# Filling a four-slot weight ring with 1 MB transfers of two pieces instead of 512 KB transfers of one

## The chip, the cores and the metric

The kernel runs on one core of one Trainium2 chip. The metric is the device time of one execution in microseconds (us), the median of several runs. The core has TensorE (matrix products), VectorE, ScalarE and GpSimd (elementwise work), SyncE (which here only issues transfers) and 16 DMA engines that move data between HBM and the on-chip memory.

## The reference, cut to what matters

Two transformer blocks on 256 tokens of width 1024, all in float32. The first block has a mixing layer (two kinds of attention), a cross attention to 256 memory rows, and a mixture of 16 experts (MoE), each computed for every token:

```
for e in range(N_EXPERTS):                    # 16
    hidden = silu(t @ w_gate[e]) * (t @ w_up[e])      # 1024 x 256 each
    y = y + gate[:, e:e + 1] * (hidden @ w_down[e])   # 256 x 1024
```

The second block has two layers, each with a Fourier part, an mLSTM part, an attention part and a squared-ReLU MLP (1024 x 4096 and back), modulated by `silu(c) @ w_mod[l]` with `w_mod` of 1024 x 6144 for each layer. Every weight is used once, so the kernel reads 446 pieces of 512 KB from HBM in the order of use.

## The kernel before

**Pieces and ring.** The weights are packed on the host as `w_stream[446][128][1024]` in float32: a piece has 4 KB in each of 128 partitions. On the chip `ring` has four slots of a piece (`RING = 4`), and `wh` and `wl` have four slots each too. Piece n lies in slot n % 4 of all three.

**What happens to a piece.** SyncE issues its transfer into `ring` (L361 for the first four, L369 in a loop, L373 for the last two). ScalarE waits for the landing and for TensorE to have begun piece n - 3 (`piece_used`), and rounds it to the high part `wh` (`hi_part`, L408). VectorE subtracts and writes the low part `wl` (`lo_part`, L1475) and counts `w_lo`. TensorE waits for `w_lo` to reach n + 1 and multiplies: high by high, high by low and low by high, all on L876. SyncE refills slot n % 4 with piece n + 4 once `w_lo` has reached n + 1:

```
for s in range(RING):
    sp.wait_ge(S("w_lo"), i * RING + (s + 1 - RING))
    sp.dma_start(ring[:, s, :], w_stream[i * RING + s]).then_inc(S(f"piece_in{s}"), 16)
```

**Order on the engines.** ScalarE and VectorE run their programs in order; the splits stand among the other work by hand, each `AHEAD = 3` pieces ahead of TensorE's use. So a split can stand behind other work of its engine, and other work behind a split.

**The MoE stage.** Pieces 66 to 257 are the MoE's, 192 of them, in 8 turns of 24 pieces (`TURN`, two experts a turn). An expert has 12 steps: gate0, mod, gate1, mod, up0, mod, up1, mod, mod, down0, mod, down1. The six "mod" pieces are those of `w_mod`, with four matmuls of 512 columns each; a gate, up or down piece has 24 of 256 columns. At each step ScalarE and VectorE first split the piece three steps on. VectorE's other work stands behind that split: after step "gate1" it multiplies the gate by the routing weight (L1750), after "up1" it forms the hidden values and their low part (L1755, L1757), with ScalarE's part (L614, L617) between; after steps 8, 19 and 23 of a turn it transposes and adds one modulation result (`modulation`, L1737 and L1740).

**The other stages.** Before the MoE come the projections and attentions of the first block (65 pieces), after it the two layers of 94 pieces each. There a dense piece has 24 matmuls of 256 columns, or of 512 in the first layer of the second block.

Of the kernel before, what the change touches and what calls it, by code (L numbers as in the profile page):

```python
# [22 lines left out]
P = 128  # L23
# [16 lines left out]
RING = 4  # L40
PIECE = 1024
# [18 lines left out]
N_PIECES = S_L + NL * LAYER_PIECES  # L60
# [65 lines left out]
def normed(name):  # L126

    if name in V_N:
        return "u_v", V_AT[name] + V_N[name]
    if name == "fin1":  # L130
        return "fin1_tile", KT
    return "norm_out", OUT_NORMS.index(name) + 1
# [70 lines left out]
def build(nc, w_stream, table_in, small_in, x_in, mem_in, ctx_in, out):  # L203
    with ExitStack() as stack:
        sems = {}

        def S(name):
            if name not in sems:
                sems[name] = stack.enter_context(nc.semaphore(name))
            return sems[name]  # L210
# [5 lines left out]
        def at(name, shape, off, dtype=F32):  # L216
            n = int(np.prod(shape[1:]))
            return nc.alloc_sbuf_tensor_at(name, list(shape), dtype, offset=base + 4 * off)

        def take(n):  # L220
            top[0] += n
            return top[0] - n
# [22 lines left out]
        ring = at("ring", [P, RING, PIECE], take(RING * PIECE))  # L245
# [109 lines left out]
        @block.sync  # L355
        def _(sp):
            for t in range(4):
                sp.dma_start(res[:, 2 * t:2 * t + 2, LAT], x_in[:, 2 * t:2 * t + 2, :]).then_inc(S(f"x_in{t}"), 16)
            sp.dma_start(table[:, 0:N_EARLY], table_in[:, 0:N_EARLY]).then_inc(S("early_in"), 16)
            for s in range(RING):  # L360
                sp.dma_start(ring[:, s, :], w_stream[s]).then_inc(S(f"piece_in{s}"), 16)  # L361
            sp.dma_start(table[:, N_EARLY:], table_in[:, N_EARLY:]).then_inc(S("table_in"), 16)
            sp.dma_start(res[:, :, CTX], mem_in).then_inc(S("mem_in"), 16)
            sp.dma_start(lw[:, :], small_in[0]).then_inc(S("lw_in0"), 16)
            with sp.Fori(1, N_PIECES // RING) as i:
                for s in range(RING):

                    sp.wait_ge(S("w_lo"), i * RING + (s + 1 - RING))
                    sp.dma_start(ring[:, s, :], w_stream[i * RING + s]).then_inc(S(f"piece_in{s}"), 16)  # L369
            for s in range(N_PIECES % RING):  # L370
                n = N_PIECES // RING * RING + s
                sp.wait_ge(S("w_lo"), n + 1 - RING)
                sp.dma_start(ring[:, s, :], w_stream[n]).then_inc(S(f"piece_in{s}"), 16)  # L373
            sp.wait_ge(S("norm_out"), normed("fin2")[1])
            sp.dma_start(out, res[:, :, LAT]).then_inc(S("stored"), 16)
            sp.wait_ge(S("stored"), 16)
# [22 lines left out]
        def _(act):  # L399
# [1 line left out]
            hi_at = [0]  # L401

            def hi_part(s, landed, used):
                act.wait_ge(S(f"piece_in{s}"), landed)
                if used is not None:

                    act.wait_ge(S("piece_used"), used)
                act.activation(wh[:, s, :], ring[:, s, :], ACT.Copy).then_inc(S("w_hi"), 1)  # L408

            def split(to):  # L410

                while hi_at[0] <= min(to, N_PIECES - 1):
                    n = hi_at[0]
                    hi_part(n % RING, 16 * (n // RING + 1), n - 3 if n >= RING else None)
                    hi_at[0] += 1

            def split_turn(i, per, base, lo, hi):

                for j in range(lo, hi + 1):
                    n = base + j  # L420
                    hi_part(n % RING, i * (4 * per) + 16 * (n // RING + 1), i * per + (n - 3))
# [218 lines left out]
            for l in range(NL):  # L640
                cols = lin_cols(l)
                n = cols.stop - cols.start
# [1433 lines left out]
def pack(inputs):  # L2076
    f = {k: np.asarray(v) for k, v in inputs.items()}
# [61 lines left out]
        for half in range(2):  # L2139
            slots += fm(f["w_up_2"][l], half * FF // 2, (half + 1) * FF // 2) + list(wd[half])  # L2140
    stream = np.stack(slots)
    assert stream.shape == (N_PIECES, P, PIECE), stream.shape

    table = np.zeros((P, N_COLS), np.float32)

# [7 lines left out]
    p = np.arange(P)  # L2153
# [84 lines left out]
```

## Time and profile before

| | |
|---|---|
| median of 3 runs | 1906.58 us (1900.94 to 1911.39) |
| span of the profiled execution | 1907.9 us |
| TensorE matmul busy | 1756.0 us, 92% |
| VectorE busy | 1065.6 us, 56% |
| ScalarE busy | 917.4 us, 48% |
| moved by the DMA engines | 242.39 MB, mean 127 GB/s |
| chain that ended last | TensorE 72%, VectorE 12%, ScalarE 6%, DMA 5%, issue 4% |

The profile is of one execution; its only own time is the span, 1.3 us above the median of the runs. "Busy" is the time in which an engine had an instruction under way; matmuls are pipelined, so a busy TensorE is not one at its peak. The chain that ended last is followed back from the last instruction, at each step to what released it. "DMA share" is the mean busy share of the 16 DMA engines, and "to landing" is the time from the issue of a transfer to its last semaphore increment.

### The profile page before, as it was taken

The numbers are of one execution on the slowest core, as the hardware profiler recorded it, in microseconds if no ns is written. First come the engines' busy times: TensorE is split into PE (matmuls) and PEld (weight loads), VectorE is DVE, ScalarE is ACT, GpSimd is POOL, SyncE is SP. The second block draws the span as 40 slices with busy tenths as digits, with TensorE's granted clock in tenths as the row PEclk, the third lists the DMA queues.
The fourth block names the chain that finished last, engine by engine and source line by source line (L and its number), as shares of the span: only waits on it lengthen the run. The fifth ranks groups of instructions, "written<-read, shape, count | busy, mean of one in ns | idle before, by whom it ended". The sixth has DMA issues, their size and how long they took to land.

```text
span 1907.9 us, 27992 instructions
## 1 busy us (share of the span) xinstructions
PE 1756.0 (92%) x10050; PEld 1434.1 (75%) x10050; DVE 1065.6 (56%) x1646; ACT 917.4 (48%) x1397; POOL 19.3 (1%) x38
## 2 busy tenths in 40 slices
PE   6999979799999998699899989999998898989997
PEld 6976468788888887477543668888886795579997
DVE  5534364577777778692376453333334955555454
ACT  5534344456666666534456254224422454547462
POOL 0000000000000000000020000000000001000000
PEclk9999689899999999799988989999999999789999
DMA  7632022277778887123000222223222240025552
GB/s 259 203 103 89 0 89 94 95 240 261 267 269 267 269 266 270 36 91 120 15 1 1 75 69 97 96 93 96 91 99 77 89 155 0 1 97 190 173 188 90
DMA packets 68307, 242.39 MB, mean 127 GB/s; under 512 B 7312, under 2 KB 10512, under 8 KB 68112
## 3 DMA queue, kind: packets, MB, share of 16 engines
q1 hardware_dynamic: 67824, 239.71, 37.8%
q0 software_dynamic: 416, 1.77, 0.3%
q8 instruction: 45, 0.74, 0.2%
q14 instruction: 22, 0.18, 0.0%
HBM read 240.40 MB, written 1.05 MB: 127 GB/s over the span
## 4 chain that ended last, share of the span: by engine, by line
PE 72%; DVE 12%; ACT 6%; DMA 5%; issue 4%; DVEq 0%; SPq 0%; ACTq 0%
PE bank L876 71%; DMA ring<-in_w_stream 5%; DVE wl L1475 3%; ACT wh L408 2%; DVE uv L1515 1%; DVE sq L1493 1%; DVE sq L1551 1%; DVE small L1542 1%; PE bank L1034 1%; ACT sq L436 1%; DVE turned L1737 0%; ACT rstd L446 0%; ACT sq L772 0%; DVE eg L1755 0%; ACT rstd L448 0%
## 5 line engine op out<-in xcount | busy, mean ns | idle before, releaser
L1475 DVE TENSOR_TENSOR wl<-ring,wh 128x1024 fp32r<-128x1024 f32 x446 | 538.7, 1224 | 342.9 <-ACT wh L408 331.6
L876 PE MATMUL bank<-uh,wh 128*128 128x256 f32 (+3 forms) x1840 | 589.8, 321 | 43.5 <-DVE ul L1504 21.7
L408 ACT ACTIVATE wh<-ring 128x1024 fp32r<-128x1024 f32 x446 | 465.0, 1054 | 329.3 <-PE bank L876 284.9
L876 PE MATMUL bank<-ul,wh 128*128 128x256 f32 (+3 forms) x1840 | 584.7, 318 | 0.0
L876 PE MATMUL bank<-uh,wl 128*128 128x256 f32 (+3 forms) x1840 | 583.6, 317 | 0.0
L876 PEld LDWEIGHTS bank<-uh,wh 128*128 128x128 f32 (+1 forms) x1840 | 350.7, 191 | 88.4 <-issue 48.0
L876 PEld LDWEIGHTS bank<-ul,wh 128*128 128x128 f32 (+1 forms) x1840 | 351.2, 191 | 28.3
L876 PEld LDWEIGHTS bank<-uh,wl 128*128 128x128 f32 (+1 forms) x1840 | 350.7, 191 | 26.5
L876 PE MATMUL bank<-hh,wh 128*128 128x512 f32 (+1 forms) x512 | 172.7, 337 | 0.8
L876 PE MATMUL bank<-hl,wh 128*128 128x512 f32 (+1 forms) x512 | 172.1, 336 | 0.0
L876 PE MATMUL bank<-hh,wl 128*128 128x512 f32 (+1 forms) x512 | 172.1, 336 | 0.0
L2023 DVE TENSOR_TENSOR hl<-sq,hh 128x512 f32 (+1 forms) x64 | 35.8, 559 | 136.4 <-ACT hh L835 136.4
L876 PEld LDWEIGHTS bank<-hh,wh 128*128 128x128 f32 x512 | 97.2, 190 | 12.0 <-issue 2.0
L876 PEld LDWEIGHTS bank<-hl,wh 128*128 128x128 f32 x512 | 97.2, 190 | 10.0
L876 PEld LDWEIGHTS bank<-hh,wl 128*128 128x128 f32 x512 | 97.2, 190 | 9.9
L830 ACT ACTIVATE sq<-bank 128x512 f32<-128x512 f32 (+1 forms) x64 | 31.3, 489 | 113.9 <-PE bank L876 113.9
L876 PE MATMUL bank<-hidh,wh 128*128 128x256 f32 x256 | 74.9, 292 | 8.4 <-DVE hidl L1757 7.4
L876 PE MATMUL bank<-sq,table 128*128 128x256 f32 (+3 forms) x64 | 34.3, 653 | 51.2 <-DVE sq L1493 40.1
L876 PE MATMUL bank<-wh,cparts 128*68 128x512 f32 x192 | 75.5, 393 | 0.8 <-DVE modv L1740 0.8
L876 PE MATMUL bank<-wl,cparts 128*68 128x512 f32 x192 | 75.5, 393 | 0.0
L876 PE MATMUL bank<-hidh,wl 128*128 128x256 f32 x256 | 72.4, 283 | 0.0
L876 PE MATMUL bank<-hidl,wh 128*128 128x256 f32 x256 | 72.4, 283 | 0.0
(240 smaller groups left out, 2041.1 us busy)
## 6 DMA issues: line engine op xcount, KB each, us to landing
ring<-in_w_stream SPq DMA_DIRECT2D x446, 512.0 KB, 3.9
table<-in_table SPq DMA_DIRECT2D x1, 1849.5 KB, 12.5
res<-in_x SPq DMA_DIRECT2D x4, 256.0 KB, 3.8
res<-in_mem SPq DMA_DIRECT2D x1, 1024.0 KB, 14.7
res<-in_ctx POOLq DMA_DIRECT2D x1, 1024.0 KB, 6.2
out_dram<-res SPq DMA_DIRECT2D x1, 1024.0 KB, 4.8
lw<-in_small SPq DMA_DIRECT2D x1, 704.0 KB, 15.7
lw<-in_small POOLq DMA_DIRECT2D x1, 704.0 KB, 4.3
```

Source lines behind the costliest of these rows:

```text
L408: act.activation(wh[:, s, :], ring[:, s, :], ACT.Copy).then_inc(S("w_hi"), 1)
L436: act.activation(dst, src, ACT.Square).then_inc(S("norm_sq"), 1)
L830: act.activation(r, bank[(b0 + j) % 4][:, 0:n], ACT.Relu).then_inc(S("job_emptied_act"), 1)
L876: ins = pe.matmul(*operands, **flags)
L1034: last = pe.transpose(bank[6][:, to * P:(to + 1) * P], prob[i % 2][:, j * P:(j + 1) * P], ident)
L1475: tt(wl[:, s, :], ring[:, s, :], wh[:, s, :].bitcast(F32), ALU.subtract).then_inc(S("w_lo"), 1)
L1493: tt(sq[0:p, 3, 0:n], sq[0:p, 3, 0:n], sq[0:p, t % 2, 0:n], ALU.add).then_inc(S("norm_add"), 1)
L1515: last = stt(o, src, g, r, ALU.mult, ALU.mult)
L1542: dve.tensor_reduce(smv(i, 0, 0, g), b, AX_X, ALU.max, negate=True).then_inc(S("sm_max"), 1)
L1551: last = ts(p, p, smv(i, 1, k), None, ALU.mult)
L2023: tt(hl[:, d, 0:n].rearrange("p a b -> p (a b)"), sq[:, 2 + j % 2, 0:n], hh[:, d, 0:n].rearrange("p a b -> p (a b)").bitcast(F32), ALU.sub ...
```

## The change

A transfer moves two pieces. On the host the stream becomes `[223][128][2][1024]`, so that the two pieces of a pair lie beside each other, 8 KB in each partition. SyncE fills slots 0 and 1, or 2 and 3, with one 1 MB transfer, and for that waits until the low part of the second of the two pieces that lay there is done. ScalarE waits for the pair's semaphore ahead of either piece. The work of splitting, its order and all matmuls are as before; so are the four slots.

```diff
-            for s in range(RING):
-                sp.dma_start(ring[:, s, :], w_stream[s]).then_inc(S(f"piece_in{s}"), 16)
+            for p in range(RING // 2):
+                sp.dma_start(ring[:, 2 * p:2 * p + 2, :], w_stream[p]).then_inc(S(f"pieces_in{p}"), 16)
...
             with sp.Fori(1, N_PIECES // RING) as i:
-                for s in range(RING):
-
-                    sp.wait_ge(S("w_lo"), i * RING + (s + 1 - RING))
-                    sp.dma_start(ring[:, s, :], w_stream[i * RING + s]).then_inc(S(f"piece_in{s}"), 16)
-            for s in range(N_PIECES % RING):
-                n = N_PIECES // RING * RING + s
-                sp.wait_ge(S("w_lo"), n + 1 - RING)
-                sp.dma_start(ring[:, s, :], w_stream[n]).then_inc(S(f"piece_in{s}"), 16)
+                for p in range(RING // 2):
+
+                    sp.wait_ge(S("w_lo"), i * RING + (2 * p + 2 - RING))
+                    sp.dma_start(ring[:, 2 * p:2 * p + 2, :], w_stream[i * (RING // 2) + p]).then_inc(S(f"pieces_in{p}"), 16)
+            for p in range(N_PIECES % RING // 2):
+                n = N_PIECES // RING * RING + 2 * p
+                sp.wait_ge(S("w_lo"), n + 2 - RING)
+                sp.dma_start(ring[:, 2 * p:2 * p + 2, :], w_stream[n // 2]).then_inc(S(f"pieces_in{p}"), 16)
...
             def hi_part(s, landed, used):
-                act.wait_ge(S(f"piece_in{s}"), landed)
+                act.wait_ge(S(f"pieces_in{s // 2}"), landed)
...
     stream = np.stack(slots)
-    assert stream.shape == (N_PIECES, P, PIECE), stream.shape
+    stream = np.ascontiguousarray(stream.reshape(N_PIECES // 2, 2, P, PIECE).transpose(0, 2, 1, 3))
+    assert stream.shape == (N_PIECES // 2, P, 2, PIECE), stream.shape
```

## Rows read from the trace of the kernel before

**Rows 1.** The page: engines' busy time, and the chain that ended last.

```profile
PE 1756.0 (92%) x10050; PEld 1434.1 (75%) x10050; DVE 1065.6 (56%) x1646; ACT 917.4 (48%) x1397; POOL 19.3 (1%) x38
...
PE bank L876 71%; DMA ring<-in_w_stream 5%; DVE wl L1475 3%; ACT wh L408 2%; DVE uv L1515 1%; DVE sq L1493 1%; DVE sq L1551 1%; DVE small L1542 1%; PE bank L1034 1%; ACT sq L436 1%; DVE turned L1737 0%; ACT rstd L446 0%; ACT sq L772 0%; DVE eg L1755 0%; ACT rstd L448 0%
```

**Rows 2.** Stretches: length, busy time of each engine, granted clock, DMA share, GB/s.

```profile
50.00:96.00 46.00, 44.69 (x379) 44.28 (x377) 27.04 (x36) 25.49 (x37) 1.04 (x1) 1.00 0.63 207
180.00:280.00 100.00, 83.91 (x374) 55.78 (x372) 43.01 (x69) 39.04 (x64) 0.00 (x0) 0.80 0.16 48
390.00:765.00 375.00, 359.43 (x2618) 319.94 (x2616) 291.34 (x378) 231.00 (x237) 0.00 (x0) 1.00 0.79 265
1470.00:1530.00 60.00, 50.33 (x265) 41.05 (x264) 52.82 (x94) 27.29 (x44) 0.00 (x0) 0.92 0.24 79
```

**Rows 3.** Waits (total, times, longest): 381 to 762, 0 to 381, SyncE's queue.

```profile
ACT wh L408 <- DMA ring<-in_w_stream: 39.1, 56, 2.6
...
ACT L408 <- DMA ring<-in_w_stream: 10.1, 7, 1.7
...
ACT wh L408 <- DMA ring<-in_w_stream: 4.9, 3, 1.9
...
SPq L369 <- DVE wl L1475: 1583.4, 440, 164.0
```

**Rows 4.** The chain of work from 540 to 640: start, length, what.

```profile
by line: DMA ring<-in_w_stream 33.8%; issue 17.0%; DVE wl L1475 16.3%; PE bank L876 13.5%; ACT wh L408 8.5%; DVE turned L1737 2.7%; DVE modv L1740 1.9%; DVE eg L1755 1.3%; ACT eg L614 1.2%; ACT L614 1.1%; DVE eg L1750 1.1%; DVEq L1740 0.5%;
...
599.91 1.24 DVE wl L1475
...
601.31 4.47 DMA ring<-in_w_stream
...
605.88 1.07 ACT wh L408
606.97 1.23 DVE wl L1475
```

**Rows 5.** Timeline of VectorE in the MoE: start, length.

```profile
382.58 1.22 DVE L1475 TENSOR_TENSOR wl<-ring,wh 128x1024 fp32r<-128x1024 f32 x1 [12.12 <-ACT wh L408]
...
563.06 1.23 DVE L1475 TENSOR_TENSOR wl<-ring,wh 128x1024 fp32r<-128x1024 f32 x1 [0.25 <-ACT wh L408]
564.20 0.70 DVE L1737 STREAM_TRANSPOSE turned<-bank 32x512 f32<-32x512 f32 x1
565.04 0.67 DVE L1740 TENSOR_TENSOR modv<-turned 32x8 f32 x4
565.83 4.63 DVE L1475 TENSOR_TENSOR wl<-ring,wh 128x1024 fp32r<-128x1024 f32 x4
...
754.26 4.63 DVE L1475 TENSOR_TENSOR wl<-ring,wh 128x1024 fp32r<-128x1024 f32 x4
```

**Rows 6.** Stretch of one turn of the MoE, columns as in rows 2.

```profile
522.00:569.00 47.00, 46.06 (x338) 41.10 (x337) 36.53 (x48) 29.45 (x31) 0.00 (x0) 1.00 0.78 268
```

**Rows 7.** The page's DMA issues: the store at the end.

```profile
out_dram<-res SPq DMA_DIRECT2D x1, 1024.0 KB, 4.8
```

**Rows 8.** The ring tile in 381 to 762, 1115 to 1465, 1700 to 1908.

```profile
L369 SPq DMA_DIRECT2D ring<-in_w_stream x192: 332/333/333, 384.0 to 759.1; - x192
...
DMA to landing us min/median/max: 3.4/4.5/5.8
...
L369 SPq DMA_DIRECT2D ring<-in_w_stream x64: 332/333/333, 1121.9 to 1463.6; - x64
...
DMA to landing us min/median/max: 3.3/3.4/4.0
...
L408 ACT ACTIVATE wh<-ring x62: 1039/1047/1060, 1704.0 to 1885.7; 128x1024 fp32r<-128x1024 f32 x62
```

**Rows 9.** A stretch near the start, the DMA queue full, columns as in rows 2.

```profile
14.00:16.00 2.00, 0.00 (x0) 0.00 (x0) 1.48 (x2) 2.00 (x3) 0.00 (x0) 1.00 0.99 422
```

**Rows 10.** Timeline of ScalarE: piece 4, and a table load in the MoE.

```profile
30.58 1.06 ACT L408 ACTIVATE wh<-ring 128x1024 fp32r<-128x1024 f32 x1 [6.21 <-PE bank L876]
...
570.80 1.28 ACT L408 ACT_TABLE_LOAD   x1 [1.68 <-DMA ring<-in_w_stream]
```

## What I predicted before the change was run

> **What bounds the kernel now.** I read the page first, then the stages, then the chain of waits inside the one stage where the weight stream matters. The page gives TensorE 92% busy and a chain that is 71% TensorE matmuls, but 5% of it is the transfer of weight pieces [rows 1]; the reader should ask where those 5% lie. The table of stretches answers: only one stage moves 265 GB/s, from 390 to 765 us, the mixture of experts (MoE); elsewhere, the loads at the start aside, it is 48 to 207 [rows 2]. The waits of ScalarE for a landed piece add up to 39.1 + 10.1 us between 381 and 762 us and to 4.9 us before it; after 762 us the list has none [rows 3]. So the MoE is the only place where the stream is near the limit, and there the chain is a ring loop: in the 100 us from 540 on the transfers hold 33.8% of it, the splits by ScalarE and VectorE 24.8%, TensorE 13.5% [rows 4].
>
> One loop can be read off the chain [rows 4]: VectorE ends the low part, 0.16 us later SyncE's transfer starts, it takes 4.47 us, ScalarE starts 0.10 us after it, 1.07 us of high part, then after 0.02 us 1.23 us of low part, and the slot is free again. That is 7.05 us for one slot, that is for four pieces of progress. The stage makes four pieces in 7.91 us: the low part of piece 69 ends at 382.58 + 1.22 = 383.8, that of piece 257 (the last of the MoE) at 754.26 + 1.23 = 755.5, so 371.7 us for 47 loops of four [rows 5]. TensorE needs 46.06 us of each 47 for one turn of 24 pieces, 7.68 us per loop [rows 6]. Before, then, TensorE and the ring are both close to binding, with some 0.8 us of room in the ring loop.
>
> **The change, part by part.** *The wait of SyncE.* A pair of slots is refilled only when the second of its pieces has its low part. For the first piece this is later than now; for the second it is the same. Nothing else that matters stands behind SyncE's wait in its queue until the store of the end, and there are 223 ring issues for 446. An issue takes 0.33 us [rows 8] of a queue that waited 1583 us in all [rows 3], so what the fewer issues save is hidden behind that wait: nothing.
>
> *The landing.* ScalarE's high part of the first piece now waits for both. A lone 512 KB transfer takes 3.4 us from issue to landing (the median of the 64 in the stage from 1115 to 1465 us) [rows 8]. The second 512 KB cost bytes over rate: where the queue was full, the engines moved 422 GB/s [rows 9], which makes 1.2 us. Dearer bounds: the MoE's 265 GB/s at a busy share of 0.79 is 335 GB/s when busy, 1.6 us [rows 2]; the lone 1 MB store took 4.8 us in all, 1.4 more than 3.4 [rows 7]. I take 1.3, nearer to the full queue since a 1 MB transfer is one: a landing of 4.7 us, between 4.6 and 5.0. In the MoE now the median is 4.5 where a lone one is 3.4, because several transfers are in flight [rows 8]; if the pairs crowd each other as much, 5.8 is the far bound.
>
> *The splits.* The work is the same, but both low parts now lie inside one loop. Back to back they start 1.13 us apart (four in 4.63 us, 1.23 the last) [rows 5]. The loop of a pair: 0.16 + 4.7 + 0.10 + 1.07 + 0.02 + 1.23 + 1.13 = 8.41 us, and it too is worth four pieces, since there are two pairs. Now 7.91, of which 7.68 are TensorE's: the pair's loop is longer than either and becomes the bound.
>
> *VectorE's other work in the loop.* In program order the gate products, the hidden low part and the first modulation of a turn stand behind the second piece of a pair, after the release; the second and third modulation (after steps 19 and 23) stand behind pieces 22 and 26, which are first pieces. There a transposition and four small sums come between the two low parts: from 563.06 to 565.83, so 2.77 us apart for 1.13, 1.64 more [rows 5]. Both fall into the same pair of slots (22 and 26 are four apart), the one that the last MoE piece is in too. Eight turns have 16 of them; the last lies behind piece 257, so 15 count: 24.6 us. I count them in full, as nothing hides them. The other pair of slots has slack for the rest. The load of ScalarE's table, 1.28 us ahead of piece 3 of a turn [rows 10], comes while VectorE is at the modulation after piece 2, and is hidden by it; without that cover it would delay the second low part by some 1.2 us in each of seven turns, 8 us.
>
> *The sum.* From 383.8 us: 47 loops of 8.41 are 395.3, and 24.6 of modulations, so 803.7 for the low part that ended at 755.5: +48.2 us. With a landing of 4.6 it is +43, with 5.0 +62, with 5.8 +100.
>
> *What is late next.* TensorE starts each piece behind its low part and idles some 7 us a turn. The waits for "piece used" then come early and stop nothing.
>
> *The other stages.* The dense ones have TensorE at 2.8 to 3 us a piece or more: 62 pieces of the last stage are split from 1704.0 to 1885.7 us, 11.9 us for four, against a loop of 8.4 [rows 8]; the first stage moves 207 GB/s, 2.5 us for each 512 KB, so 10 for four [rows 2]. The four raw pieces of a stage's start can be three now (where the split stops at the first of a pair), and the missing one is fetched once its partner is split. From the start of a piece on TensorE, the split of the one three ahead (2.4 us), the issue, the landing of 4.7 and a split of 2.4 make 9.7 us, where six pieces of 2.8 make 17. I charge nothing; that cover of 7 us is gone only where pieces take under 1.6 us. At the start of the kernel the first refill is issued one low part later, behind the same table, memory and layer weights as now; its first piece is split at 30.58 us after ScalarE had waited 6.21 us for TensorE [rows 10]: nothing, at most 3 us if both pairs are late there.
>
> The trace against a rule: the full queue moves 422 GB/s and a lone 512 KB takes 3.4 us [rows 8, 9]. The Trainium skill, "DMA: Bandwidth & Descriptors", section "Anatomy of one DMA — SWDGE (gpsimd) path", has for its path a fixed 2.0 us plus bytes over 436 GB/s: 3.2 us for 512 KB, near the row though that path is not this one, and 4.4 for 1 MB. By that the loop would be 8.1 and the sum an estimated +34 us instead of +48.
>
> **The rivals.** *Larger transfers pay (the other side).* The engines are 79% busy in the MoE [rows 2] and its transfers land 1.1 us later than lone ones [rows 8]. If that crowding is a cost per transfer that half as many transfers lose, the bound moves back to TensorE: at most 8 x 0.94 us, the part of a turn in which it idles now [rows 6], so -8 us, 1899. It decides only when a 1 MB landing is under 7.91 - 0.52 - 3.71 = 3.7 us (0.52 is the modulations' share of a loop), that is when the second 512 KB cost 0.3 us or less; the full queue never moved them in less than 1.2 [rows 9]. The Trainium skill, same page, section "Rules for kernel authors", asks for 128 partitions and at least 1 MiB per transfer for the most bandwidth; by that rule alone this change would gain. The trace has the limit in the time to landing, not in the bandwidth [rows 4].
>
> *Crowded pairs.* Two 1 MB transfers in flight together land at 5.8: +100 us, 2007. For it: 4.5 against 3.4 now. Against it: only two can be in flight where now there are up to four, the second issued at least two low parts, 2.3 us, behind the first; it delays the later one, whose pair of slots has the slack that the modulations leave it.
>
> *The clock falls.* TensorE would be 46 us busy in a turn of 6 x 8.41 + 2 x 1.64 = 53.7. Stretches of before with 84% busy have a granted clock of 0.80 and 0.92 [rows 2]; the MoE is at 1.00, the 2.4 GHz level, throughout. A mean of 0.86 uses up the idle time of a turn and decides; at 0.80 a turn takes 46 / 0.80 = 57.5, 3.8 us more, 30 in all: 1985. For it: TensorE's share in the MoE falls from 98% to 86%. Against it: the idle time comes in short pieces, one or two a loop, and the MoE has such pieces now.
>
> *Covered anyway.* The ring is ahead of TensorE by enough that only a part shows, or the modulations fall outside the loop: +10 to +35, 1930. Against it: the loop is a closed chain and no depth of prefetch shortens it; the lead with which TensorE enters the stage is spent once, a few us.
>
> **How the numbers follow.** The profiled span is 1907.9 us, the median of the runs 1906.6; the sum is 1907.9 + 48.2 = 1956.1, less 1.3 to stand against the median: 1955. Chances: the pair's loop binds as summed (1942 to 1972) 0.62; crowded pairs or fallen clock (1972 to 2010) 0.2; partly covered (1916 to 1942) 0.1; no difference 0.03; faster 0.05. The range reaches from 1936 to 1995, into both neighbours; the likeliest case alone has 1942 to 1972. A difference under 0.5%, 9.5 us, can't be told from none here: slower 0.92, same 0.03, faster 0.05.
>
> **What would show it.** In the profile after: 1 MB landings with a median near 4.7 us; the MoE longer by 48 us with turns of 53.7 us instead of 47, and other stages within 2 us of now; ScalarE's waits for the ring in the MoE up from 49 us to over 100, always ahead of first pieces; in the chain of waits a loop of one transfer, one high part and two low parts; a granted clock of 1.00 in the MoE. Wrong would make it: landings under 3.7 us (no loss) or near 5.8; a clock under 0.86 in the MoE; gaps in a dense stage that end at a landing.

## The result, and the profile after

| | before | after |
|---|---|---|
| median, 4 runs each | 1903.76 us (1899.11 to 1911.39) | 1977.07 us (1973.32 to 1980.15) |
| span of the profiled execution | 1907.9 us | 1974.3 us |
| ratio after / before | | 1.0384, 95% interval 1.0353 to 1.0416 |

The change costs 3.8%. By the profiled spans it is 1974.3 - 1907.9 = +66.4 us, by the medians +73; the traces can only speak of the 66.4.

The page of the kernel after, its busy time and the chain that ended last, against [rows 1]:

```profile
PE 1775.1 (90%) x10050; PEld 1442.5 (73%) x10050; DVE 1062.3 (54%) x1646; ACT 915.6 (46%) x1397; POOL 19.6 (1%) x38
...
PE 63%; DMA 12%; DVE 11%; ACT 7%; issue 5%; DVEq 0%; SPq 0%; ACTq 0%
...
ring<-in_w_stream SPq DMA_DIRECT2D x223, 1024.0 KB, 4.8
```

The transfers of the ring take a median of 4.8 us to land. The engines' instructions are as many as before; the transfers' share of the chain went from 5% to 12%. Where that is, the splits of the MoE show: the tile `ring` of the kernel after from 381 to 840 us (durations in ns, then the first and the last start).

```profile
L1475 DVE TENSOR_TENSOR wl<-ring,wh x192: 1217/1224/1228, 385.9 to 822.1; 128x1024 fp32r<-128x1024 f32 x192
...
DMA to landing us min/median/max: 4.7/4.8/6.0
```

The line with `x192` gives a measure that is used for every kernel below. The first of the 192 is the low part of piece 69, the last that of piece 260. In the kernel before, the first starts at 382.6 and the last, the fourth of the group that starts at 754.26, at 757.7 [rows 5]: 375.1 us. After: 822.1 - 385.9 = 436.2 us. So +61.1 of the +66.4 us lie between these two low parts, +3.3 before them and 1152.2 - 1150.2 = +2.0 behind them. Piece 257 ends its low part at 814.69 + 1.23 = 815.9 (a row below), so up to there, the bound of the forecast, it is 815.9 - 387.1 = 428.8 against 371.7 us: +57.1, and +4.0 in the last three pieces.

Stretches of the kernel after, against [rows 2] and [rows 6]: the MoE and one turn of it (columns as there).

```profile
390.00:830.00 440.00, 381.83 (x2643) 330.46 (x2643) 292.29 (x383) 232.00 (x241) 0.00 (x0) 0.96 0.64 228
499.50:554.40 54.90, 49.97 (x341) 44.08 (x341) 37.10 (x48) 29.90 (x31) 0.00 (x0) 0.94 0.66 231
```

A turn takes 54.9 us for 47. The DMA engines are less busy (0.64 for 0.79) and move less (228 GB/s for 265), so it is not their rate that holds the stage up: they stand idle between transfers. The Trainium skill, "DMA: Bandwidth & Descriptors", section "Rules for kernel authors", asks for transfers of at least 1 MiB for the most bandwidth; here the transfers of that size moved 37 GB/s less than those of half of it.

The waits of the kernel after from 381 to 824 us (total, times, longest), against [rows 3]:

```profile
ACT wh L408 <- DMA ring<-in_w_stream: 144.8, 74, 5.3
...
PE bank L876 <- DVE modv L1740: 20.3, 7, 3.3
```

ScalarE waits 144.8 us for landings where it waited 49.2. The chain of the kernel after in the MoE, the longest pieces from 600 to 700 us, against [rows 4]:

```profile
615.73 4.77 DMA ring<-in_w_stream
620.61 1.07 ACT wh L408
...
622.84 1.23 DVE wl L1475
624.23 4.81 DMA ring<-in_w_stream
...
632.77 4.70 DMA ring<-in_w_stream
...
641.20 4.79 DMA ring<-in_w_stream
...
648.53 0.71 DVE turned L1737
...
650.16 1.24 DVE wl L1475
651.56 4.87 DMA ring<-in_w_stream
...
660.20 0.17 DVE modv L1740
660.49 6.49 PE bank L876 x33
667.02 1.07 ACT wh L408
```

From one transfer to the next it is 8.50, 8.54 and 8.43 us: the loop of a pair, forecast at 8.41. Where a modulation stands between the two low parts it is 651.56 - 641.20 = 10.36 us. In the next such loop the chain leaves the ring for 6.49 us of TensorE.

### The profile page after: what moved, and what is told of

It is laid out like the page before. It is cut to its first block, busy times and chain, and to the rows that moved or that the text cites. A ratio compares the mean times of both kernels' runs of the same rounds, so it can differ in the third digit from the quotient of the medians.

```text
span 1974.3 us, 27109 instructions
## 1 busy us (share of the span) xinstructions
PE 1775.1 (90%) x10050; PEld 1442.5 (73%) x10050; DVE 1062.3 (54%) x1646; ACT 915.6 (46%) x1397; POOL 19.6 (1%) x38
## 4 chain that ended last, share of the span: by engine, by line
PE 63%; DMA 12%; DVE 11%; ACT 7%; issue 5%; DVEq 0%; SPq 0%; ACTq 0%
PE bank L876 62%; DMA ring<-in_w_stream 12%; DVE wl L1475 4%; ACT wh L408 3%; DVE uv L1515 1%; DVE sq L1493 1%; PE bank L1034 1%; DVE turned L1737 1%; DVE sq L1551 1%; ACT sq L772 1%; DVE small L1542 1%; ACT sq L436 0%; ACT rstd L446 0%; ACT rstd L448 0%; DVE modv L1740 0%
## 5 line engine op out<-in xcount | busy, mean ns | idle before, releaser
L876 PE MATMUL bank<-wh,cparts 128*68 128x512 f32 x192 | 78.9, 411 | 20.5 <-DVE modv L1740 20.3
L876 PE MATMUL bank<-hidh,wh 128*128 128x256 f32 x256 | 75.4, 295 | 21.8 <-DVE hidl L1757 19.7
L876 PEld LDWEIGHTS bank<-hidh,wh 128*128 128x128 f32 x256 | 49.3, 193 | 33.7 <-issue 27.4
```

What stands on the lines that cost most here:

```text
L876: ins = pe.matmul(*operands, **flags)
```

## Experiments

Each kernel was run beside the kernel before on the same chip, but not all on one chip: the ratios can be compared with one another, the medians only roughly. The table has for each the median and ratio, and from its profile the start of the first low part of the MoE's 192 (F), of the last (L), and what is left from there to the end of the span.

| kernel | median us | ratio (95%) | F | L - F | span - L |
|---|---|---|---|---|---|
| before | | | 382.6 | 375.1 | 1150.2 |
| after | 1977.07 | 1.0384 (1.0353 to 1.0416) | 385.9 | 436.2 | 1152.2 |
| e1_pair_release | 1927.3 | 1.0126 (1.0102 to 1.0149) | 378.5 | 396.0 | 1151.6 |
| e2_mods_moved | 1955.37 | 1.0282 (1.0255 to 1.0309) | 374.6 | 419.0 | 1155.5 |
| e3_half_bytes | 1927.1 | 1.0115 (1.007 to 1.016) | 376.1 | 393.5 | 1154.7 |
| e5_less_pe | 1971.06 | 1.0348 (1.0313 to 1.0382) | 380.0 | 436.8 | 1155.3 |
| e6_deep_pairs | 1908.9 | 1.0035 (1.0015 to 1.0056) | 381.4 | 373.2 | 1157.2 |
| e7_deep_single | 1905.55 | 1.0009 (0.9993 to 1.0025) | 376.4 | 373.2 | 1150.5 |
| e5b_before_less_pe | 1902.27 | 0.9985 (0.9963 to 1.0007) | 375.8 | 371.4 | 1153.7 |
| e4_before_mods | 1903.28 | 1.0003 (0.9984 to 1.0022) | 374.5 | 372.8 | 1147.7 |
| e8_deep_mods | 1902.03 | 0.9989 (0.9969 to 1.001) | 373.3 | 371.8 | 1152.2 |

F and the rest move by several us between kernels that are alike there (F is 374.5 in e4_before_mods and 382.6 in the kernel before), so a single profile tells nothing finer than that outside the MoE.

**The release alone.** e1_pair_release is the kernel before with one of the change's two halves: the wait is for the pair, but each piece has its own 512 KB transfer, and ScalarE waits for its own piece only.

```diff
                 for s in range(RING):
-                    sp.wait_ge(S("w_lo"), i * RING + (s + 1 - RING))
+                    if s % 2 == 0:
+                        sp.wait_ge(S("w_lo"), i * RING + (s + 2 - RING))
                     sp.dma_start(ring[:, s, :], w_stream[i * RING + s])...
```

> Half of the change: slots are refilled by pairs, but each pair by two 512 KB transfers with a semaphore each. Theory (the ring loop of a pair in the MoE: release, landing, a high part, two low parts): the first piece lands after about 3.4 us again and the second after about 4.6, so a loop is 7.2 us through the second piece, under TensorE's 7.7, and only the two loops a turn with a modulation between the low parts (about 8.8) stick out: MoE 10 to 20 us longer than before, 1915 to 1925 us in all. Rival (refilling by pairs costs as such, as fewer transfers are in flight): close to the changed kernel, 1965 to 1977.

Measured: L - F is 396.0 us, 20.9 over the kernel before, just above the 10 to 20 us expected, and the time of 1927.3 us is 2 us above its range; the rival is far off. The remaining 436.2 - 396.0 = 40.2 us of the change come from moving both pieces as one transfer on which the first piece must wait. Taken in this order, a third of the loss in the MoE is the coarse release and two thirds the larger landing. They are no prices of their own, since a part of either can be hidden behind TensorE's work.

**The bytes.** e3_half_bytes is the kernel after, with pair transfers that bring only half of each piece.

```diff
-    sp.dma_start(ring[:, 2 * p:2 * p + 2, :], w_stream[...])
+    sp.dma_start(ring[:, 2 * p:2 * p + 2, 0:512], w_stream[...][:, :, 0:512])
```

> The changed kernel, but after the first fill each transfer moves only the first half of each of its two pieces (the rest of a slot keeps old weights), so 512 KB by one transfer for two pieces. Release and order are those of the changed kernel. Theory: the landing falls from 4.8 to about 3.5 us, the loop from 8.5 to 7.2 plus modulations, so TensorE binds again apart from the modulated loops: 1910 to 1922 us. Rival (the coarse release is what costs, not the bytes that it waits for): 1965 or more.

Its tile `ring` from 370 to 780 us:

```profile
L1475 DVE TENSOR_TENSOR wl<-ring,wh x192: 1217/1224/1228, 376.1 to 769.6; 128x1024 fp32r<-128x1024 f32 x192
...
DMA to landing us min/median/max: 3.5/3.6/4.2
```

The landing falls from 4.8 to 3.6 us and L - F to 393.5 us, 42.7 less than after, with the same pair release, semaphore and order. The time, 1927.1 us, is 5 us above the range expected, but nowhere near the rival's. The result agrees with e1_pair_release from the other side: the time until the first high part may start is what the larger transfer costs. It is not the whole 47 x 1.2 = 56 us, because TensorE comes back as the bound before that: in a stretch of its chain from 575 to 645 us TensorE has 57.8%, the transfers 11.2%. This kernel also halves the traffic; that the traffic is not what costs is shown by e6_deep_pairs below, which moves all of it at 270 GB/s.

**The modulations out of the pairs.** e2_mods_moved is the kernel after with `MOD_STEPS = (8, 20, 22)` for `(8, 19, 23)`, so that the second and third modulation stand behind the second piece of a pair.

> The changed kernel with the second and third modulation of a turn moved behind the second piece of a pair (after steps 20 and 22 of 24). Theory: each of 15 modulations leaves the loop and gives back 1.6 to 2.1 us, and TensorE's wait of 3 us for the third modulation at each turn's start goes too, though that lies beside the loop: 25 to 30 us less than the changed kernel, 1947 to 1953, MoE turns of 51 us. Rival (modulations are hidden anyway, the landing alone sets the pace): no change, 1972 to 1980.

Measured: L - F falls by 17.2 us and the ratio from 1.0384 to 1.0282, some 19 us, less than the 25 to 30 us expected; the median of 1955.37 us is 2 us above its range. ScalarE's timeline of this kernel and then its chain, around the start of a turn:

```profile
581.99 1.06 ACT L408 ACTIVATE wh<-ring 128x1024 fp32r<-128x1024 f32 x1 [1.84 <-DMA ring<-in_w_stream]
583.07 1.28 ACT L408 ACT_TABLE_LOAD   x1
584.36 1.06 ACT L408 ACTIVATE wh<-ring 128x1024 fp32r<-128x1024 f32 x1
```

```profile
576.99 4.82 DMA ring<-in_w_stream
...
583.07 1.28 ACT L408
...
586.86 4.84 DMA ring<-in_w_stream
...
595.43 4.96 DMA ring<-in_w_stream
```

The load of ScalarE's table now stands bare between the two high parts of a pair: this loop takes 586.86 - 576.99 = 9.87 us, the next 8.57. The prediction had named this price for the case that the modulation no longer covers it. 24.6 us of modulations less 7 x 1.28 = 9.0 us of loads is 15.6, near the 17.2; with the 0.3 us more that seven of the modulations cost (see below) it is 17.7.

**Is TensorE still the bound anywhere in the MoE?** Two kernels leave out one of the three products (high by low) of the gate, up and down matrices, after and before.

```diff
                 mm(o, h, xh, start=start, stop=False, **flags)
+                if less:
+                    return mm(o, lo, xh, start=False, stop=stop, **flags)
                 mm(o, h, xl, start=False, stop=False, **flags)
```

> The changed kernel without one of the three products (the low part of the activations by the high part of the weights) in the MoE's gate, up and down pieces: 16 of 24 matmuls remain, about 15 us less work of TensorE in each of the 8 turns. Theory (the ring loop binds): the MoE stage keeps its length within 8 us, 1966 to 1977 in all. Rival (TensorE, its clock or its late starts bind a part of each turn): 20 us or more less, under 1957.

> The kernel before without the same product in the MoE's gate, up and down pieces (16 of their 24 matmuls remain). Theory: before, the single-slot loop of 7.05 to 7.4 us stands just under TensorE's 7.7, so taking a third of TensorE's work leaves a MoE of 335 to 350 us for 372, 1875 to 1885 in all. Rival (TensorE alone bound it before): 7.7 falls to 5.2 us per loop, over 80 us less.

The MoE of either, 390 to 820 us of e5_less_pe, then 390 to 740 us of e5b_before_less_pe:

```profile
390.00:820.00 430.00, 319.25 (x1860) 258.63 (x1860) 284.69 (x371) 226.16 (x233) 0.00 (x0) 0.88 0.64 229
```

```profile
390.00:740.00 350.00, 284.17 (x1794) 231.73 (x1793) 271.35 (x350) 218.22 (x224) 0.00 (x0) 0.95 0.80 268
```

With the pairs, TensorE's share of the stage falls from 87% to 74% and L - F does not move (436.8 for 436.2). So neither TensorE's work nor its lower granted clock (0.96 after, 0.88 here) sets the pace after the change. The surprise is the other one: before the change too, TensorE at 81% gives only 371.4 for 375.1 us. Its waits from 379 to 745 us, and the shares of its chain from 540 to 640 us:

```profile
ACT wh L408 <- DMA ring<-in_w_stream: 77.8, 97, 2.0
PEld bank L876 <- issue: 56.4, 37, 3.4
DVE wl L1477 <- ACT wh L408: 55.4, 77, 1.8
by line: DMA ring<-in_w_stream 43.3%; DVE wl L1477 18.1%; issue 17.0%; ACT wh L408 11.7%; DVE turned L1739 2.7%; DVE modv L1742 1.9%; DVE eg L1757 1.8%; PE bank L876 1.7%; DVE eg L1752 0.8%; SPq L369 0.7%; ACT eg L614 0.6%; DVEq L1742 0.5%;
...
614.66 4.59 DMA ring<-in_w_stream
...
630.34 4.63 DMA ring<-in_w_stream
...
637.55 4.49 DMA ring<-in_w_stream
```

TensorE has 1.7% of this chain: with less work for TensorE the ring sets the pace. The ring of single slots was itself at about 371 / 47.75 = 7.8 us for four pieces, no more than 0.1 below the pace of the kernel before. The prediction's 0.8 us of room in its loop, read off one loop at its shortest, was not there. In this chain a loop with nothing between takes 7.2 us, as from 630.34 to 637.55; but from 614.66 to 630.34 it passes through the hidden values, a modulation and the splits that stand behind them in program order, and such stretches use the room up. The 335 to 350 us of the stage and the 1875 to 1885 us expected here were wrong, and so was the rival of over 80 us less.

**More slots.** The memory has room for a second raw ring during the MoE. `mring` has eight slots; `wh` and `wl` keep four, the other stages keep `ring`. e6_deep_pairs fills it by pairs, e7_deep_single by single pieces.

```diff
+        mring = at("mring", [P, MRING, PIECE], w0 + 5632)      # MRING = 8
...
+            with sp.Fori(1, N_MOE // MRING) as i:
+                for q in range(MRING // 2):
+                    sp.wait_ge(S("w_lo"), i * MRING + (S_MOE + 2 * q + 2 - MRING))
+                    sp.dma_start(mring[:, 2 * q:2 * q + 2, :], w_stream[...]).then_inc(S(f"moe_in{q}"), 16)
```

> Pairs by 1 MB transfers, but in the MoE stage the raw pieces lie in a ring of eight slots (four pairs) in memory that this stage leaves free; high and low parts keep four slots. Theory (only the ring loop made the pairs slow): the loop of 8.5 us is now worth eight pieces, so TensorE's 7.7 us per four pieces binds: the MoE is 361 to 372 us long (372 before, 429 with the change), 1890 to 1903 us in all. Rival (a 1 MB transfer costs as such, by crowding or a slower rate): still slower than before, over 1912.

> The same ring of eight slots in the MoE, filled by 512 KB transfers of one piece. Theory: the size of a transfer matters only through the loop, so it is within 4 us of the kernel with eight slots and pairs, 1890 to 1903 us. Rival (larger transfers use the engines better): 5 us or more slower than that one.

Tile `mring` and the longest pieces' shares of the chain (560 to 660 us) of e6_deep_pairs, then tile `mring` of e7_deep_single:

```profile
L1507 DVE TENSOR_TENSOR wl<-mring,wh x192: 1216/1222/1227, 381.4 to 754.6; 128x1024 fp32r<-128x1024 f32 x192
...
DMA to landing us min/median/max: 4.6/4.8/6.3
by line: PE bank L907 78.3%; issue 5.5%; DVE wl L1507 3.9%; ACT wh L439 3.1%; DVE eg L1787 2.8%; DVE turned L1769 2.1%; DVE modv L1772 1.5%; DVE hidl L1789 1.4%; ACT hidh L648 1.4%; DVEq L1772 0.4%; ACTq L438 0.1%; DVEq L1506 0.1%; ACTq L43
```

```profile
L1508 DVE TENSOR_TENSOR wl<-mring,wh x192: 1214/1222/1227, 376.4 to 749.6; 128x1024 fp32r<-128x1024 f32 x192
...
DMA to landing us min/median/max: 3.4/4.5/5.8
```

The pair still lands in 4.8 us, no transfer is left in the chain, and L - F is 373.2 us with either size. TensorE has 78.3% of the chain. With eight slots the change would cost nothing in the MoE. That the deep ring gains only 1.9 us there, and less work for TensorE only 3.7, shows that before the change the two limits lay within 0.1 us per four pieces of each other. So the loss is not the transfer's size by itself but that size against four slots. The two medians are 3.4 us apart, within the 4 us expected, but both miss the 1890 to 1903 us. e7_deep_single is as fast as before; e6_deep_pairs is still 0.35% slower than before, between its theory and its rival of over 1912 us. Its other stages keep pairs on four slots, and its F and its rest are 5.0 and 6.7 us over those of e7_deep_single, which is also as much as these vary by themselves. The traces show 1.7 us of it, at 68 us (see the other stages below); where the remainder of its 0.35% lies stays open.

**A better version?** e4_before_mods is the kernel before and e8_deep_mods is e7_deep_single, each with `MOD_STEPS = (8, 20, 22)`.

> The kernel before with the second and third modulation moved behind steps 20 and 22, as in the run on the changed kernel. Theory: with single slots the low part ahead of a modulation frees its own slot, so the move gives nothing but delays for others: within 5 us of before, to either side. Rival (the move is good or bad by itself, whatever the pairs): it gives back 15 us or more here too.

> Eight raw slots in the MoE, filled by 512 KB transfers of one piece, and the second and third modulation moved behind steps 20 and 22. Theory: with eight slots TensorE sets the MoE's pace at 47.0 us a turn, of which about 1 us is its wait for the low part behind a modulation; with the modulations elsewhere a turn is 46.0 to 46.5 us: 4 to 8 us under before, 1895 to 1899 us. Rival (a modulation only shifts the same wait to another step): within 4 us of before.

They take 2.3 and 1.4 us off L - F (372.8 and 371.8 us) and neither shows in the time: both intervals hold 1. For e4_before_mods that was expected; of e8_deep_mods 4 to 8 us were expected, and its rival, within 4 us of before, is what came (1902.03 beside 1904.95). No version was found that beats the kernel before by more than the measurement can tell.

## Why the prediction came out as it did

The direction, the place and the main mechanism held; 1977 us is inside the range, but above the 1942 to 1972 of the likeliest case, which had a chance of 0.62. It lies in the part that was given 0.2 for crowded pairs or a fallen clock, and neither was the cause: that the time is inside the range owes something to luck. Its size was +48.2 against +66.4 by the spans. Of the 18.2 us that are missing, 8.9 lie in the sum for the MoE and 9.3 in terms that were charged nothing. The medians differ by 6.9 us more than the spans, since the span before lies 4.1 us above its median and the one after 2.8 us below its own.

**The landing: held, 0.1 us low.** 4.8 us median for 4.7. Over 47 loops that is some 5 us. The crowded pairs (5.8) fell; so did the rival on the other side, which needed under 3.7. By the estimate from the Trainium skill, "DMA: Bandwidth & Descriptors", section "Anatomy of one DMA — SWDGE (gpsimd) path", 4.4 us, the loop would have been 8.1 us; the measured loops are 8.43 to 8.54.

**The loop: held.** Plain loops of 8.5 us for 8.41, one transfer, one high part and two low parts, as written. ScalarE's 74 waits of 144.8 us are all ahead of first pieces.

**The modulations: the mis-sized term.** Charged 1.64 us each, 10.05 us for a loop. VectorE's timeline after, where the third modulation of a turn stands:

```profile
657.70 1.23 DVE L1475 TENSOR_TENSOR wl<-ring,wh 128x1024 fp32r<-128x1024 f32 x1 [4.05 <-ACT wh L408]
658.85 0.70 DVE L1737 STREAM_TRANSPOSE turned<-bank 32x512 f32<-32x512 f32 x1
659.69 0.67 DVE L1740 TENSOR_TENSOR modv<-turned 32x8 f32 x4
660.77 1.23 DVE L1475 TENSOR_TENSOR wl<-ring,wh 128x1024 fp32r<-128x1024 f32 x1 [0.41 <-DVE modv L1740]
```

The low parts start 3.07 us apart here, not 2.77 as in [rows 5], which show the second modulation of a turn: at the end of a turn's loop a gap of 0.41 us lies behind the modulation. With the longer landing such a loop has 10.4 to 10.6 us, which is why a turn takes 54.9 and not 53.7 us. The 0.3 us in 7 places and the landing together are 7 of the missing 8.9 us; the rest is not taken apart.

**The tail of the MoE: charged nothing, cost 4.0 us.** The sum stopped at piece 257. VectorE's timeline after, at the end of the stage:

```profile
814.69 3.50 DVE L1475 TENSOR_TENSOR wl<-ring,wh 128x1024 fp32r<-128x1024 f32 x3
822.10 1.23 DVE L1475 TENSOR_TENSOR wl<-ring,wh 128x1024 fp32r<-128x1024 f32 x1 [3.91 <-ACT wh L408]
...
824.95 1.89 DVE L1770 TENSOR_TENSOR res<-bank,res 128x512 f32<-128x512 f32 x3 [0.21 <-DVE modv L1740]
```

The low part of piece 260 stands in program order ahead of the sums into `res`, on which the next stage waits: TensorE stands 10.6 us there after the change (until 829.7), and 6.6 us before it (until 765.3). It is the first of a pair that is fetched only after piece 257's low part, so VectorE is idle for 3.91 us where before it had four low parts back to back [rows 5]. TensorE's wait is 4.0 us longer, which are the 4.0 us of the last three pieces. The prediction asked what stands behind a waiting instruction inside the turn, and not at the stage's edge.

**TensorE's idle time and clock: wrong in the particulars.** The prediction had TensorE wait for low parts alone and expected a clock of 1.00. It also waits at step 1 of each turn for the third modulation of the turn before (20.3 us in 7 waits, six of them of 3.0 to 3.3 us and one of 1.9), which now stands behind a low part that comes late. TensorE's timeline at that place, and the stretches just before, behind and after it:

```profile
660.49 0.69 PE L876 MATMUL bank<-wh,cparts 128*68 128x512 f32 x1 [3.09 <-DVE modv L1740]
```

```profile
655.00:657.00 2.00, 2.00 (x19) 2.00 (x18) 0.00 (x0) 0.39 (x1) 0.00 (x0) 1.00 1.03 410
660.50:663.50 3.00, 3.00 (x10) 2.33 (x11) 2.41 (x2) 1.85 (x2) 0.00 (x0) 0.50 0.16 25
664.00:667.00 3.00, 3.00 (x24) 2.68 (x23) 1.33 (x2) 1.67 (x2) 0.00 (x0) 1.00 0.92 341
```

After 3.09 us of idleness the granted clock is 0.50, the level of 1.2 GHz, for some 3 us, then 1.00 again. All seven waits were followed by such a stretch; the mean of the stage, 0.96, stays well above the 0.86 at which the rival of the falling clock was to decide. The slow stretch is part of the 6.49 us of TensorE that the chain shows here, but costs no measurable time: the low part at 660.77 ends at 662.0, and with 0.16 us to the issue and 4.8 to the landing its pair is there at about 667.0, when TensorE is too. At the seven turn starts the transfer comes last at this point in three and TensorE in four, there by about 0.1 us at most, by the same reckoning. e5_less_pe, with a clock of 0.88 and the same length, shows that the rival of the falling clock is not the cause.

**The other stages: nothing charged, some 1 us shown.** ScalarE's waits for landings after 824 us are 33.0 us in 14, where it had none. They are hidden: behind the MoE TensorE's matmuls wait for low parts twice, 3.4 us in all, after the change as before it. Before the MoE ScalarE waits 21.8 us for landings in 6 waits, for 4.9 in 3 [rows 3], and the chain of the kernel after shows one that is not hidden:

```profile
58.96 7.26 DMA ring<-in_w_stream
...
68.62 25.52 PE bank L876 x216
```

A refill that landed after 7.26 us held TensorE up, for 0.98 us. All four kernels with 1 MB transfers there have this wait (0.5 us in two, 1.0 and 1.7 us), and none of the seven others: it is a steady price, and a gap in a dense stage that ends at a landing, which the prediction had named as a sign against it. The prediction allowed "at most 3 us" at the start, and F is 3.3 us later; but in e2_mods_moved, which has the same pairs there, F is 374.6, so the part beyond that wait is not shown to come from the change.

## What to carry to other kernels

In a ring, count the closed loop, not the bandwidth: from the release of a slot through issue, landing and the work up to the next release, divided by the pieces that one turn of the loop advances. Joining two pieces of a four-slot ring puts the second piece's bytes ahead of the first piece's use and halves the number of independent loops; with eight slots the same join cost nothing in the MoE. And a room of 10% read off the shortest loop of an in-order program is no room until a run that relieves the other engine shows it; look also at the edges of a stage, where the next stage's work stands behind a prefetch.

## What the runs showed of the hardware

- A 1 MB transfer of 8 KB in each partition landed in a median of 4.8 us, in the MoE and in the stage from 1115 to 1465 us alike, a 512 KB one of 4 KB in 3.4 us, and a 512 KB one of two rows of 2 KB in 3.6 us. Issuing the last kind took SyncE 0.54 us, the other two 0.33.
- Doubling the bytes added 1.4 us to a lone landing, but only 0.3 us to the median with the queue of the MoE's eight slots: 4.8 us by pairs (4.6 to 6.3), 4.5 us by single pieces (3.4 to 5.8).
- Waits of 3.0 to 3.3 us of an otherwise busy TensorE (six) and one of 1.9 us were each followed by some 3 us at a granted clock of 0.50, in a stage that had 1.00 throughout before. Of two waits of 2.05 us, the one that ended at 537.6 was followed by 0.50 and the one that ended at 592.4 was not (1.00 from 592.5 to 595.5).
